# Turning the next tile's keys and values during the current tile's preparation in a gated delta stage

## The edit

On TensorE the next tile's keys and values are turned before this tile's scaled keys are turned, and the next tile's gates are spread after that and before this tile's key products. Odd tiles use banks 5 and 7 for the turned keys and values; the others stay single. On VectorE the next tile's scaling and differences (`laid`) stand ahead of this tile's two products (`decayed`), and the values are scaled after the differences. ScalarE's and GpSimd's programs are not touched.

```diff
+        KB, VB = (0, 5), (1, 7)
 ...
-            for m in range(TILES):
+            def laid(m):
                 r = ROWS[m]
                 dve.wait_ge(kT_mm, m + 1)
-                dve.tensor_tensor(kn[0:r, m, :, :], pb[0][0:r, :, :], bc(rinv[0:r, m, 4:8], r, P), ALU.mult)\
+                dve.tensor_tensor(kn[0:r, m, :, :], pb[KB[m % 2]][0:r, :, :], bc(rinv[0:r, m, 4:8], r, P), ALU.mult)\
                     .then_inc(kn_ok, 1)
-                dve.tensor_tensor(vb[0:r, m, :, :], pb[1][0:r, :, :], bc(v["beta"][0:r, m, :], r, P), ALU.mult)\
-                    .then_inc(vb_ok, 1)
-
                 dve.wait_ge(gr_mm, m + 1)
-                if m >= 2:
-                    dve.wait_ge(l_ok, 2 * (m - 1))
 ...
                 dve.tensor_tensor(dt_[0:r, m % 2, :, 0:r], hb(nu[0:r, 0:r], r, r), gr, ALU.add).then_inc(diff_ok, 1)
+                dve.tensor_tensor(vb[0:r, m, :, :], pb[VB[m % 2]][0:r, :, :], bc(v["beta"][0:r, m, :], r, P), ALU.mult)\
+                    .then_inc(vb_ok, 1)
+
+            def decayed(m):
+                r = ROWS[m]
                 dve.wait_ge(dec_ok, m + 1)
                 dve.wait_ge(kk_mm, m + 1)
 ...
+            laid(0)
+            for m in range(TILES):
+                if m + 1 < TILES:
+                    if m >= 1:
+                        dve.wait_ge(l_ok, 2 * m)
+                    laid(m + 1)
+                decayed(m)
 ...
-            for m in range(TILES):
+            def turned(m):
                 r = ROWS[m]
                 t = slice(m * P, m * P + r)
-                if m >= 1:
-                    pe.wait_ge(kn_ok, m)
-                    pe.wait_ge(vb_ok, m)
+                if m >= 2:
+                    pe.wait_ge(kn_ok, m - 1)
+                    pe.wait_ge(vb_ok, m - 1)
                 for h in range(GH):
-                    pe.transpose(pb[0][0:r, h, :], S.cs[:, GH + h, t], S.ident[:, :])
+                    pe.transpose(pb[KB[m % 2]][0:r, h, :], S.cs[:, GH + h, t], S.ident[:, :])
                 for h in range(GH):
-                    mm = pe.transpose(pb[1][0:r, h, :], S.cs[:, 2 * GH + h, t], S.ident[:, :])
+                    mm = pe.transpose(pb[VB[m % 2]][0:r, h, :], S.cs[:, 2 * GH + h, t], S.ident[:, :])
                 mm.then_inc(kT_mm, 1)
 
+            def spread_gates(m):
+                r = ROWS[m]
                 if m >= 1:
                     pe.wait_ge(diff_ok, m)
 ...
+            turned(0)
+            spread_gates(0)
+            for m in range(TILES):
+                r = ROWS[m]
+                t = slice(m * P, m * P + r)
+                if m + 1 < TILES:
+                    turned(m + 1)
                 pe.wait_ge(kn_ok, m + 1)
                 if m >= 1:
                     pe.wait_ge(knT_ok, m)
                 for h in range(GH):
                     mm = pe.transpose(pb[6][:, h, 0:r], kn[0:r, m, h, :], S.ident[0:r, 0:r])
                 mm.then_inc(knT_mm, 1)
+                if m + 1 < TILES:
+                    spread_gates(m + 1)
                 pe.wait_ge(knT_ok, m + 1)
 ...
```

## What the kernel has to compute

```python
def gated_delta_chunked(q, k, v, g, beta, s0):
    ...
    gc = jnp.cumsum(gc, axis=-1)
    causal = jnp.tril(jnp.ones((C, C), bool))
    strict = jnp.tril(jnp.ones((C, C), bool), -1)
    diff = gc[..., :, None] - gc[..., None, :]
    decay = jnp.where(causal, jnp.exp(jnp.where(causal, diff, 0.0)), 0.0)
    kb = kc * bc[..., None]
    lmat = jnp.where(strict, jnp.einsum('bnhid,bnhjd->bnhij', kb, kc) * decay, 0.0)
    ...
    u = tmat @ (vc * bc[..., None])
    ...
    a_intra = jnp.einsum('bnhid,bnhjd->bnhij', qc, kc) * decay
```

## Where the time went without the edit

| | us |
|---|---|
| median of 3 runs (lowest to highest) | 2140.48 (2139.14 to 2142.03) |
| the profiled execution, its span | 2137.2, 2135.5 |
| first turn of keys to last `aT` (five tiles) | 281.95 to 313.55 |
| first level product of GpSimd (`LM`, L862) | starts 313.99 |
| from 281.9 to 314.0: busy PE, PEld, VectorE, ScalarE | 23.38, 20.96, 17.00, 14.25 |
| same stretch, VectorE at L688 waiting for ScalarE's L798 | 9.4 in 4 waits |
| same stretch, ScalarE at L793 waiting for TensorE's L941 | 15.3 in 5 waits |

### Profiler output for the unedited kernel

One profiled execution on the slowest core, in us unless ns is written; L12 is line 12 of the kernel. 1 busy time (PEld: TensorE's weight loads), 2 busy tenths in 40 slices (PEclk: granted clock), 3 DMA queues, 4 the chain that ended last, 5 costly groups with the idle time before them and its releaser, 6 DMA issues. The chain is left out here.

```text
span 2135.5 us, 19188 instructions
## 1 busy us (share of the span) xinstructions
PE 1572.4 (74%) x5356; PEld 818.8 (38%) x5356; DVE 1465.4 (69%) x3504; ACT 497.8 (23%) x1356; POOL 840.6 (39%) x733
## 2 busy tenths in 40 slices
PE   5999759977768677776767775775666766676867
PEld 2548659854324333343323342332333323322311
DVE  3224444452798879888699997797677776784964
ACT  1213241131126112351222431121112120211211
POOL 0001026320144434345434454434765647563541
PEclk9999879968978798898799998988778877888989
DMA  4201040054499999899999899999899999999997
GB/s 192 81 4 40 5 149 1 1 190 163 169 420 357 393 418 420 335 375 419 418 420 406 354 419 419 418 419 404 299 415 418 407 419 375 419 400 407 406 420 311
DMA packets 111217, 667.65 MB, mean 313 GB/s; under 512 B 13132, under 2 KB 18540, under 8 KB 41288
## 3 DMA queue, kind: packets, MB, share of 16 engines
q0 software_dynamic: 83456, 587.24, 67.7%
q1 hardware_dynamic: 27656, 79.19, 9.9%
HBM read 657.59 MB, written 12.29 MB: 314 GB/s over the span
## 5 line engine op out<-in xcount | busy, mean ns | idle before, releaser
L1795 POOL DMA_INDIRECT ex_uv<-in_peer_uv_dram,ex_pick x544 | 682.5, 1255 | 865.0 <-PE ex_out L1888 344.7
L1888 PE MATMUL ex_out<-ex_uv,ex_diag 128*128 128x512 f32 (+1 forms) x1404 | 757.5, 683 | 288.2 <-ACT ex_diag L1867 261.9
L1810 DVE CUSTOM_DVE_ANT_0 ex_uv<-ex_uv,ex_xn 128x1024 f32<-128x1024 f32 x544 | 657.1, 1221 | 168.9 <-DMA ex_uv<-in_peer_uv_dram,ex_pick 160.9
L1888 PEld LDWEIGHTS ex_out<-ex_uv,ex_diag 128*128 128x128 f32 (+1 forms) x1404 | 271.1, 206 | 708.8 <-ACT ex_diag L1867 424.6
L1829 DVE SCALAR_TENSOR_TENSOR ex_hres<-ex_uv,ex_w,ex_hres 128x1024 f32<-128x1024 f32 x193 | 246.5, 1277 | 0.0
L1855 ACT ACTIVATE ex_ge<-ex_dots 128x2 f32<-128x2 f32 x272 | 55.3, 203 | 806.3 <-DVE ex_dots L1810 806.0
L1867 ACT ACTIVATE ex_diag<-sc_ident,ex_w 128x128 f32<-128x128 f32 x319 | 124.5, 391 | 200.3 <-DVE ex_w L1820 198.3
L2073 PE MATMUL r_pq<-ex_ring,r_xnT 128*128 128x512 f32 (+1 forms) x160 | 84.7, 673 | 23.0 <-DMA ex_ring<-in_peer_wq_dram 14.9
L1230 POOL DMA_INDIRECT sa_region<-in_cache_rows_dram,sa_page_row x64 | 69.0, 1079 | 21.2 <-issue 19.2
L398 PE MATMUL pj_acc<-sw_w_rest,sh_mixX 128*128 128x512 f32 (+3 forms) x160 | 64.5, 546 | 0.0
L333 DVE COPY sh_h_tok<-pj_acc 128x512 f32<-128x512 f32 (+3 forms) x10 | 5.7, 572 | 79.1 <-PE pj_acc L398 79.1
(11 more groups left out here) (470 smaller groups left out, 2095.2 us busy)
## 6 DMA issues: line engine op xcount, KB each, us to landing
ex_ring<-in_peer_wq_dram SPq DMA_DIRECT2D x40, 512.0 KB, 9.9
ex_ring<-in_w_o_dram SPq DMA_DIRECT2D x24, 512.0 KB, 10.3
ex_uv<-in_peer_uv_dram,ex_pick POOLq DMA_INDIRECT x544, 14.0
pj_w_conv<-in_w_in_dram SPq DMA_DIRECT2D x3, 2048.0 KB, 7.8
sw_w_rest<-in_w_in_dram SPq DMA_DIRECT2D x5, 912.0 KB, 17.0
as_win<-in_win_rows_dram SPq DMA_DIRECT2D x8, 512.0 KB, 7.9
out_dram<-in_state_win_kv_dram SPq DMA_DIRECT2D x1, 4064.0 KB
sg_cs<-in_w_in_dram SPq DMA_DIRECT2D x3, 912.0 KB, 10.1
```

The source lines that it names most:

```text
L1795: pool.indirect_dma_start(self.uv[:, j % SLOTS, :], None, self.I["peer_uv"], bass.IndirectOffsetOnAxis(self.pick[:, m % 2, k:k + 1], 0))\
L1810: dve.tensor_tensor_reduce(u, u, self.xn[:, m % 2, :], 1.0, 0.0, ALU.mult, ALU.add, self.dots[:, n // BATCH % 2, at:at + 1])\
L1888: mm = pe.matmul(self.out[0:r, half, :], self.diag[:, i % D_SLOTS, 0:r], self.uv[:, s, c:c + 512], start=(j == ours[0]), stop=(j == ours[-1]))
```

## Forecast, written ahead of the run

TensorE's order was taken to bound the preparation at about 4.2 us a tile; three periods 2.0 us shorter each and a fourth about 2 us made some 8 us less, giving 2132.5 us, range 2129 to 2137.

## Timing with the edit

Change in run time: -0.44%.

The changed kernel takes 2130.74 us in the median of 6 runs (2129.49 to 2133.86), against 2140.48 us before; the ratio of the runs is 0.9956, with a 95% interval of 0.9943 to 0.9969. In a second series, with the kernel before beside it again, it was 2133.05 against 2139.63 us, ratio 0.9969 (0.9956 to 0.9982). Both intervals hold a gain of 7.6 us (7.6 / 2140 is 0.36%), which is what the two traces show in the preparation.

A forecast was written before the change was run, and what follows sets the result against it.

The forecast's parts named there:

- the link in the old loop: Preparation before the change: VectorE waits 2.51 us for ScalarE's exponentials, then scales the next keys; one tile takes 6.19 us.
- the new bound: Preparation after the change: TensorE's turns, gates and products in their order set the period, about 4.2 us a tile.
- the start stays where it was: Start of the preparation: no time gained or lost, since the first tile has to be laid first.
- three periods: Steps from tile to tile in the preparation: three of them shrink by 2.0 us each.
- the fourth with the drain: Last step of the preparation, with the small tile's drain: about 2 us less, its turns and gates being done early.
- the total of 8 us: Whole preparation: some 8 us less before GpSimd can begin the solve.
- all of it at the end of the kernel: Solve and later stages: the whole gain reaches the end, since no transfer waits to eat it; they merely start earlier.
- Its strongest opposite: Preparation: the clock falls early, TensorE needs near 8 us a tile, time about 2147 us; slower was given 0.03.

## Looking back

### Why the prediction was right, and the step that missed

The cause. The preparation of five tiles became 7.6 us shorter (32.04 to 24.45 us), because its period fell from 6.19 to 4.05 us a tile. Before, VectorE stood 2.51 us a tile waiting for the exponentials and only then scaled the next tile's keys, so the next tile's differences, exponentials and products began behind them. Two more exponentials a tile made the old period 0.40 us longer, from 6.19 to 6.59; in the changed kernel they cost 0.34 us over three tiles. The gain needs both engines' orders together. With TensorE's early turns and the other banks (5 and 7) alone the kernel took 2143.56 us beside 2140.41; with VectorE's new order alone, 2145.06; with both orders but the old banks, 2136.09, and a preparation 4.3 us shorter. The other banks are worth 3.3 of the 7.6 us in the traces: without them TensorE stood 2.07 us before the second tile's turn and 0.39 us a tile at the end.

Point by point:

- The prediction named the exponentials as the link in the old loop. Right, as the two added exponentials show.
- It put TensorE as the new bound, with a period of about 4.2 us. TensorE's loads follow without an idle gap for 4.05 us, and the period is their sequence. The size was 0.15 us too long. It did not count ScalarE's copy of the scaled keys, which stands between two parts of that sequence and is as tight: in the last such step TensorE loaded 0.65 us less for the gates, stood 0.17 and 0.43 us before the products, and the step was 4.05 us all the same.
- It said that the start stays where it was, since the first tile has to be laid first. This is the step that failed. The second tile's turns now stand ahead of the first tile's turn of scaled keys, and at that moment TensorE was still on its slower clock (granted 0.52 from 283.79 to 290.00 us, near the 1.2 GHz level), so that two groups of turns took 0.87 us of loading each. The turn of the first tile's scaled keys began 4.96 us behind the first turn instead of 3.20, and the first `L` 9.19 instead of 7.31: 1.88 us lost. In a second trace of the changed kernel, where the clock was granted at 1.00 from 5.3 us after the first turn on, it was 8.76, so 1.45 us lost.
- It took 2.0 us from each of three periods and about 2 us from the fourth with the drain. Measured were 2.14, 2.15, 2.59 and 2.58. The third step holds a piece that is not the change's: before, the clock had fallen in tile 3 and its step was 6.64 us instead of 6.19. These surpluses, 1.46 us in all, cancel most of the 1.88 lost at the start. That the total of 8 us came so near to the measured 7.6 is therefore in part luck.
- It expected all of it at the end of the kernel, since nothing else waits behind the preparation. The two series of runs gained 9.7 and 6.6 us, with intervals that both hold 7.6. The two spans also differ by 7.7 us, but that is closer than single traces can show, as what follows the preparation took 1821.5 us before and 1819.6 and 1824.8 in two executions after.
- Its strongest opposite, a clock that falls in the denser stretch, did not come in the trace of the changed kernel: from 290 to 309 us the granted clock was 1.00. It came in the run with VectorE's order alone, where TensorE idled 2.72 us before the products and then had 0.50.

### What to carry to other kernels

When several engines go round one loop per tile, look for the engine that waits in its program's order with the next tile's work standing behind the wait; moving that work ahead pays only if the engine that feeds it brings its part forward too, since here each half alone gained nothing (2143.56 and 2145.06 us beside 2140.41) and both together saved 7.6 us in the trace. Walk through the single buffers once more in the new order: a product's bank that is freed behind the next tile's laying closed a longer loop, 7.08 us instead of 6.19. And look at the first tile apart from the period, because what is brought forward delays it, here by 1.88 and 1.45 us in two traces.

### What was not expected of the hardware

The added exponentials, without a bias and from a constant tile into another, took 0.42 us for two, 0.21 each from start to start. The kernel's own, with a bias per partition and in place, follow at 0.29 (294.56 to 294.85) for the same 128x128. The two forms differ in both points, and which one makes it was not tried.

TensorE's clock did not rise at the same point of the preparation in every execution of the new order: in one trace it was granted 0.52 in the mean of the first 6.2 us after the first turn, and in the one with the added exponentials it was 1.00 from 3.2 us after it on. There the first `L` began 8.27 us behind the first turn instead of 9.19, although the added exponentials stand ahead of it, so the loss at the start varies by about a microsecond with the clock.
